# Column sums of squared tiles between two blocks: all on TensorE, with fewer unread products

### What is the reference?

```python
# end of the first block
f = jnp.square(jax.nn.relu(h @ w_ff1)) @ w_ff2
x = x + rms_norm(f, g_post_ffn)
# start of the second block
h = _rmsnorm(x, g_mix[i]) * (1.0 + sc1[:, None, :]) + sh1[:, None, :]
proj = jnp.einsum('bsd,de->bse', h, w_in[i])
# with
y = xf * lax.rsqrt(jnp.mean(xf * xf, axis=-1, keepdims=True) + EPS)
```

### What does the change do?

TensorE makes the column sums of each of the eight squared tiles, in order, straight from the buffer. VectorE's copy and three additions into SSQ are gone. Behind each of the first seven tiles stand four unread products; behind the last there are ten, as before.

```diff
         ffn(FFN1, 0, 16)
         norm(IN2, 24, SSQF, SQF)
-        for n in range(3):
+        for n in range(4):
+            pe.wait_ge(even_ready, n + 1)
+            columns(SQ[0], TP[1], n == 0, False).then_inc(even_used, 1)
+            fill(4, IN2)
             pe.wait_ge(odd_ready, n + 1)
-            columns(SQ[1], TP[1], n == 0, False).then_inc(odd_used, 1)
-            fill(12, IN2)
-        pe.wait_ge(even_used, 4)
-        columns(SSQ, TP[1], False, False)
-        pe.wait_ge(odd_ready, 4)
-        columns(SQ[1], TP[1], False, True).then_inc(odd_used, 1)
-        fill(10, IN2)
+            columns(SQ[1], TP[1], False, n == 3).then_inc(odd_used, 1)
+            fill(10 if n == 3 else 4, IN2)
         norm_spread()
         fill(14, IN2)
...
-        def add_even(k):
-
-            if k % 2 == 0:
-                dve.wait_ge(even_ready, k // 2 + 1)
-                if k == 0:
-                    dve.tensor_copy(SSQ[:, :], SQ[0][:, :]).then_inc(even_used, 1)
-                else:
-                    dve.wait_ge(even_used, k // 2)
-                    dve.tensor_tensor(SSQ[:, :], SSQ[:, :], SQ[0][:, :], ALU.add).then_inc(even_used, 1)
-
-        residual(XT, lambda k: V("g_post_ffn", k), 2, add_even)
+        residual(XT, lambda k: V("g_post_ffn", k), 2)
         norm(D, RMS_EPS, first=KT_N, summed=(odd_used, 4))
```

### Where does the old version spend its time?

How to read it: one execution, slowest core, us unless ns; L and a number is a source line. 1 busy time by engine, 2 the same in 40 slices (tenths; PEclk the granted TensorE clock), 3 DMA queues, 4 the chain that set the end, 5 groups by cost and what they waited for, 6 DMA issues and landing times.

```text
span 2652.0 us, 29603 instructions
## 1 busy us (share of the span) xinstructions
PE 2547.3 (96%) x11294; PEld 2051.5 (77%) x11294; DVE 1528.7 (58%) x2093; ACT 982.7 (37%) x1464; POOL 444.0 (17%) x383
## 2 busy tenths in 40 slices
PE   7999999989999999999999998998999999999996
PEld 5887788878888888888874786675878888888875
DVE  5775687364223232234647988876356666666665
ACT  4111477233112021121225686545243444334441
POOL 0965465000000000000000311211001111111111
PEclk9999999999999999999899999999999999999998
DMA  4643121231111111111310111000211111111111
GB/s 160 210 156 137 41 69 60 80 111 57 48 48 48 48 47 55 40 58 52 144 36 9 37 56 39 6 8 23 106 35 56 43 54 50 62 56 52 41 48 72
DMA packets 54636, 169.65 MB, mean 64 GB/s; under 512 B 7559, under 2 KB 11399, under 8 KB 54471
## 3 DMA queue, kind: packets, MB, share of 16 engines
q1 hardware_dynamic: 43696, 129.18, 15.0%
q0 software_dynamic: 10816, 38.81, 4.1%
HBM read 151.79 MB, written 12.68 MB: 62 GB/s over the span
## 4 chain that ended last, share of the span: by engine, by line
PE 83%; DVE 8%; ACT 4%; issue 4%; DMA 0%; SPq 0%; DVEq 0%; POOL 0%; ACTq 0%; POOLq 0%
PE G L1570 39%; PE G L2076 13%; PE TP L2099 10%; PE G L1590 4%; PE TP L2006 2%; ACT TK L1344 2%; PE G L1924 1%; PE TP L1808 1%; PE G L1940 1%; PE G L1787 1%; PE TP L1613 1%; PE TP L1636 1%; PE G L1603 1%; PE TP L1813 1%; PE TP L1758 1%
## 5 line engine op out<-in xcount | busy, mean ns | idle before, releaser
L1570 PE MATMUL G<-XH,whi 128*128 128x512 f32 x1232 | 386.3, 395 | 1.3 <-ACT T L1330 1.1
L1570 PE MATMUL G<-XL,whi 128*128 128x512 f32 x1232 | 380.1, 390 | 0.0
L1570 PE MATMUL G<-XH,wlo 128*128 128x512 f32 x1232 | 379.9, 390 | 0.0
L1015 ACT ACTIVATE whi<-raw 128x1024 fp32r<-128x1024 f32 x119 | 125.3, 1053 | 415.4 <-PE G L1570 376.4
L1570 PEld LDWEIGHTS G<-XH,whi 128*128 128x128 f32 x1232 | 230.4, 188 | 53.8 <-issue 5.3
L1570 PEld LDWEIGHTS G<-XH,wlo 128*128 128x128 f32 x1232 | 231.6, 188 | 48.5
L1570 PEld LDWEIGHTS G<-XL,whi 128*128 128x128 f32 x1232 | 231.6, 188 | 48.5
L2824 DVE SCALAR_TENSOR_TENSOR XT<-TP,mod,XT 128x512 f32<-128x512 f32 x214 | 160.4, 749 | 48.4 <-PE TP L2099 48.4
L2148 DVE TENSOR_TENSOR wlo<-raw,whi 128x1024 fp32r<-128x1024 f32 x107 | 138.0, 1291 | 60.4 <-ACT whi L1015 60.2
L2099 PE MATMUL TP<-UOH,RH 128*128 128x512 f32 x428 | 166.9, 390 | 2.8 <-issue 1.5
L2812 DVE TENSOR_TENSOR RL<-raw,RH 128x256 fp32r<-128x256 f32 x214 | 94.2, 442 | 129.2 <-ACT RH L1495 129.2
(11 more groups left out here) (352 smaller groups left out, 4717.4 us busy)
## 6 DMA issues: line engine op xcount, KB each, us to landing
raw<-slabs SPq DMA_DIRECT2D x183, 512.0 KB, 3.5
ADA<-ada SPq DMA_DIRECT2D x48, 512.0 KB, 4.3
x_spill<-XT POOLq DMA_DIRECT2D x2, 4096.0 KB, 13.7
BIAS<-tab_spill POOLq DMA_DIRECT2D x8, 960.0 KB, 4.7
XT<-xT SPq DMA_DIRECT2D x8, 512.0 KB, 9.5
XRE<-xT POOLq DMA_DIRECT2D x8, 512.0 KB, 4.0
XRE<-x_spill POOLq DMA_DIRECT2D x8, 512.0 KB, 3.7
XT<-x_spill POOLq DMA_DIRECT2D x1, 4096.0 KB, 14.6
```

Source lines behind the costliest of these rows:

```text
L1015: act.activation(whi[b][:, :, :].rearrange("p k n -> p (k n)"), raw[b][:, :], ACT.Copy).then_inc(hi_ready, 1)
L1570: last = pe.matmul(G[b][:, half, :], w[b][:, k, :], x[:, k, half * HALF:(half + 1) * HALF], start=(at_k == 0 and n == 0), stop=(at_k == KT ...
```

### How long did it take before?

| | |
|---|---|
| time, median of 3 runs | 2652.56 us (2651.59 to 2654.7) |
| the profiled execution: time, span | 2653.75 us, 2652.0 us |
| TensorE matmul busy | 2547.3 us (96%) |
| VectorE busy | 1528.7 us (58%) |
| ScalarE busy | 982.7 us (37%) |
| mean granted TensorE clock | 0.986 |
| chain of waits: TensorE, VectorE, ScalarE | 83%, 8%, 4% of the span |

### What did the forecast say?

TensorE was taken to bound the stage: at half clock from 1297, 18 us plus 2.7 us to 1317.7, then ten products and the spread as before, 5 to 6 us later; forecast 2658.5 us, 2650 to 2665 in 8 of 10 cases.

### Faster or slower?

About level: a run takes 0.43% more time than it did.

The changed kernel takes 2665.48 us (median of 5 runs, 2664.18 to 2666.0) against 2653.64 us before (median of 5, 2651.59 to 2654.7). The ratio is 1.0043, 95% interval 1.0031 to 1.0054: it is slower, by 11.8 us of the medians. The profiled execution took 2665.48 us, with a span of 2663.6 us.

A forecast was written before the change was run, and what follows sets the result against it.

The forecast's parts named there:

- TensorE, and not VectorE, sets the end of the stage: Stage of squares and column sums: VectorE finishes the residual early, while TensorE works on through sums and unread products.
- The last square: ScalarE's final square in the stage: could come about 2.9 us earlier once VectorE's copy and three additions are gone.
- At full clock the eight sets and the products between them would take 21 us: TensorE's sums: from near 1289, 8 x 1.75 + 7 x 1.0 us, ending at 1310, some 2 us earlier.
- The clock falls and has little to lift it: TensorE's clock in the stage: falls to 0.5 during sums mixed with products; four products per set do little to raise it.
- A tile costs 4.5 us at half clock: TensorE per squared tile at half clock: about 2.7 us of sums plus 1.8 us of products.
- The clock falls no later than near 1297: TensorE's clock: with four products per set it should fall no later than in the kernel before, near 1297.
- the sum: Stage end from 1297: 18 us for tiles 3 to 6, 2.7 us for tile 7's sums; 5 to 6 us later.
- The way to the other side: Stage clock full, or half only as briefly as before: end about 3 us earlier, 2649.5 us; no separate chance given.

### Why was the prediction wrong?

The forecast was slower, 2658.5 us, at most 2665.0; measured were 2665.48 us, a ratio of 1.0043 (1.0031 to 1.0054) to before. The direction and the mechanism held; the loss was about twice the 5.9 us that was forecast.

**The main cause.** TensorE paces the stage and runs 37 of its 45 us at half clock. In the changed kernel a set of column sums is sixteen weight loads with one streamed column each, and four unread products between two sets did not hold the clock: it stood at 0.50 (1.2 GHz) for 37 us in a row, and a tile took 5.12 us (3.20 us of sums, 1.92 us of products). The stage from the first square to the scaling grew from 32.39 to 45.31 us. With the same number of sets and products, but the sets in a form in which the squares stream through the array, the clock stayed at 1.00 (2.4 GHz), a tile took 2.65 us, the stage 27.13 us and the kernel 2649.21 us, a ratio of 0.9975 to before. So sets and products of the same number and length are a gain at full clock and a loss at half clock; 45.31 us at the mean clock of 0.59 make 26.7 us of full clock, close to those 27.13 us.

**TensorE, and not VectorE, sets the end of the stage: right.** The last residual tile came early, at 1297.59 us, and the sums went on to 1320.58 us. The last square, though, which the prediction had about 2.9 us earlier, came 8.7 us later when counted from the first square (28.66 us after it, against 19.95 us before): ScalarE waited 4.06 us for TensorE to free a buffer before each of the last four squares.

**At full clock the eight sets and the products between them would take 21 us and end some 2 us earlier than the sums before: right.** In the run with streamed squares the last sums ended 20.2 us after the first began (1308.66 - 1288.46), and 2.7 us earlier than before, counted from the first square. So the number of sums was not the cost.

**The clock falls and has little to lift it: right.** Two further runs bear it out from both sides. With twelve products behind each of the first seven tiles the clock stayed at 1.00 throughout, and despite 56 products more the kernel took 2661.29 us, 4.2 us less than with four. With no product behind them the clock was at half as with four, and the kernel took 2653.77 us (ratio 0.9997). Four products therefore bought no clock, and at half clock they were pure length: seven times 1.92 us is 13.4 us, about the whole loss. Holding the clock with twelve products cost more than it gave back: without any the kernel was 7.5 us faster, at half clock.

**A tile costs 4.5 us at half clock: this step failed in size.** It took 5.12 us. The sums were put at 2.7 us, from a one-us window of the kernel before that showed eight instructions at a clock of 0.61, read as "toward 6 per us". But a window also counts instructions that only reach into it: in the changed kernel full-clock windows show ten or eleven where sixteen take 1.68 us, 9.5 per us, and half-clock windows show six or seven where sixteen take 3.20 us, 5.0 per us. Doubling the 1.75 us that the prediction itself gave a set at full clock would have given 3.5 us. From the fourth tile on the miss is worth four times 0.63 us and 0.5 us for the last set, 3.0 us.

**The clock falls no later than near 1297, eight us after the sums begin, and the sum took 1297 itself: this step failed too, and is the larger miss.** It fell at 1287.8 us, some 3.4 us after they began (1284.38). The time of the fall had been taken from the kernel before, where twelve products follow the first set. Fewer products went with an earlier fall in the run with only these products cut as well: the clock fell near 1290.0 us, 2.3 us after the first set began (1287.70), against 6.9 us in the kernel before (1289.66 to 1296.6), each in one profiled execution. The sum took eight us of full clock, three tiles; the trace has 12.4 us for the first three tiles (1284.54 to 1296.90), 4.4 us more. Both misses together are 7.4 us on the 5.8 us that the sum gave, 13.2 us, beside a stage that grew by 12.92 us.

**The way to the other side did not come.** It needed a clock that stays full, which these sets and four products did not give. With the clock held by the streamed form the kernel took 2649.21 us, where 2649.5 us was named, but that agreement is partly luck: the gain was 5.6 us on the 2654.8 us measured beside it, not about 3 us. The sums did end 2.7 us earlier; left out were the last ten products and the spread, which took 4.47 and 2.19 us before and 2.31 and 1.80 us at full clock, 2.55 us less.

**The two parts are not a sum.** With the eight sets alone, and the products where they were, the kernel took 2660.46 us (ratio 1.0023); with the four products in place of twelve alone it took 2654.19 us (1.0001), although the clock was at half for some 26 us there: with five sets TensorE still waited for squares, 2.06 and 0.54 us before two of them, and had time to lose. In this stage, half clock cost most where TensorE was the engine that the stage waits for.

The Trainium skill, in "TensorE: Matmul & The Clock Gate", section "HAM oscillation — how this bites in real kernels", names idle gaps of TensorE as what lets the clock fall. The trace here differs: in the changed kernel TensorE's matmul records fill 45.31 of 45.31 us, and the clock was at half for 37 of them. By that rule alone the clock would have stayed full and the stage would have been near the 27.13 us of the run with streamed squares.

What stays open is which property of the one-column products matters to the clock; the runs show only that sets of this form, with four products or none between them, led to half clock, and that sets of the same length with streamed squares did not.

### What carries over to other kernels?

Unread products between small matmuls have to be weighed against leaving them out: here twelve behind each set held the clock (2661.29 us), four did not (2665.48 us), and none was the fastest of the three (2653.77 us), although the clock was at half. Before work is moved to TensorE, its price should be taken at both clock levels, from whole instruction groups and not from counts in short windows, and a trace should show whether the clock holds with the moved work. Where the work can be laid out so that the data stream and the constant is the loaded weight, that form is worth a run: here it took the same length and the clock held (2649.21 us), though the step that would bring the sums into the layout of the norm was not timed.

### What did the runs show of the hardware that was not expected?

- TensorE busy without a gap by its records still ran at 1.2 GHz for 37 us; sixteen one-column instructions took 1.68 us at full and 3.20 us at half clock.
- Two halves of 512 float32 columns against a matrix of ones took 1.72 us, as long as those sixteen (1.68 us), and the clock stayed at 1.00 through eight such sets with only four products between them.
- A stage with 252 TensorE instructions (twelve products behind each tile, 40.67 us) was shorter than one with 196 (four behind each, 45.31 us).
